# Retention in two chunks of 256 with a state between them, an earlier prologue, and softmax denominators behind the value products

## The chip, the cores and the metric

The kernel runs on one core of a Trainium2 chip. The metric is device time in microseconds (us) of one launch, on the slowest core, which here is the only one. A core has TensorE (PE, matrix products and transposes), VectorE (DVE), ScalarE (ACT), GpSimd (POOL), and DMA queues that SyncE (SP) and other engines issue. PE writes to PSUM, which the code takes in banks of 512 fp32 columns on 128 partitions.

## The reference, cut to what matters

One layer of a diffusion backbone runs over 128 context tokens and 512 latent tokens. One input projection feeds attention (8 heads, keys of 64 + 32, values of 64), retention (4 heads of 128) in both directions, and gates. The change concerns these two functions:

```python
def block(qs):                                   # _mla_attend
    s = einsum('bqhd,bkhd->bhqk', qn, k_nope) + einsum('bqhr,bkr->bhqk', qr, k_rope)
    p = softmax(s.astype(float32) * scale, axis=-1)
    return einsum('bhqk,bkhd->bqhd', p, v)

lg = log_sigmoid(decay_logit)                    # _retention_dir, chunks of C tokens
def step(S, inp):
    qc, kc, vc = inp
    sc = einsum('bihd,bjhd->bhij', qc, kc) * dmat            # decay lg*(i-j), j <= i
    intra = einsum('bhij,bjhe->bihe', sc, vc)
    cross = einsum('bihd,bhde->bihe', qc * q_dec, S)
    S_new = S * c_dec + einsum('bjhd,bjhe->bhde', kc * k_dec, vc)
    return S_new, intra + cross
```

The reference takes C = 64; the result doesn't depend on C but for rounding. Context starts from a zero state, and its final states are outputs; latents start from given states, and read all 640 keys in attention. The two directions of retention are added; a group norm per head, a scale and a SiLU gate follow.

## The kernel before, in words

Products with weights are made from two fp16 halves (high and low) of each operand, three products each. Attention and retention are in fp32, which PE works off as two instructions a product and one a transpose; the trace's groups count instructions.

**The input map** (the block in `c1`, lines 662 to 1177) makes the projection in 36 slabs of 128 output rows, `sl = 4q + b`. SP loads a slab's weights, ACT and DVE split them (`pre_head`, `pre_rest`, L282 and L288) some slabs ahead of PE, PE makes the slab's product (L306: 3 products, 8 rows of blocks, two halves of 320 tokens), and DVE (L1045) or, for gates from slab 20 on, ACT (a sigmoid, L880) takes it out of PSUM. At slab 20 ACT also does the SiLU of retention's gate (L873). Between the slabs each engine's `prepare(sl)` puts in side work, listed by slab: norms of the latents, queries `q_h`, keys `k_h`, values `v_all`. The bank pair `ps_n` serves this and is free from slab 27 on. Each engine works off its own list in order, waits on semaphores, and is written out by hand.

**Attention with retention** (the block in `c2`, from 1179) follows when all engines have met behind the map. Its work is in ten units. Units 0 and 1 are four heads of the context each; units 2 to 9 are one head of the latent queries each, in five slots `k` (`body(u, k, i)`). For a latent head: PE makes scores of 128 queries against 640 keys (`score`, L1582, into `ps_s`, two buffers), DVE takes the negated maximum (L1378), ACT the exponential from PSUM with its sum (L1290), DVE the sum's reciprocal (L1391) and scales the probabilities by it (L1398), PE transposes them (`turn_probs`, L1602, four per key tile, into `pt`), ACT (L1298) and DVE (L1386) take turns at copying them out, and PE multiplies with values (`attend`, L1620, into `po`, two column tiles). Scores run one unit ahead. `high` (ACT, L1304) and `low` (DVE, L1404) then split the sums straight from `po` into scaled fp16 halves; a unit's first value product waits for the last unit's `low`.

Retention fills units 3 to 6, one head each, with one piece a slot: keys of one tile (128 tokens) against all 512 latent queries (`ret_score`, L1646), a mask on DVE (L1443) by a decay table of 896 columns per head (`decay_logs`, L1414 and L1416), and in the next slot the values (`ret_values`, L1665) and the entering states (L1663), all in `ry`. Means and variances of the group norm are in units 5 to 9 (`mean_of`).

At the front of this block stand, once: the decay's logarithm, a chain of small DVE operations on 8 columns (L1462 to L1477); transposes of retention's values (`turn`, L1630, L1411); the context's scores (L1574), maxima (L1375) and scaled probabilities (L1396); the mask tables of head 0; a bound for retention's output (L1484, L1486); and the two output scales (`act_scale`, L152 and L140 to L143), each from a short PE sum (L1681, L628). The first value products wait for the scales:

```python
pe.wait_ge(s("att_scaled"), 1)
pe.wait_ge(s("ret_scaled"), 1)
attend(0)
```

At the end DVE splits the next stage's first weights (`lin.rest`, L288), then `low` of unit 9; the next stage's first product is L323.

## Time and profile before

| | |
|---|---|
| three runs | 2239.14, 2242.61, 2244.73 us |
| median | 2242.61 us |
| the profiled execution, its own time | 2247.16 us |
| its span in the profile | 2245.3 us |
| busy shares of the span: PE, DVE, ACT, POOL | 94%, 80%, 56%, 19% |
| the input map's last sigmoid starts | 347.07 us |
| first score of attention, first product behind it | 350.71 us, 529.24 us |

The span is what the hardware profiler saw between the first and the last instruction; the execution's own time has some 2 us around it. Times inside the profile count from the start of the span. A row's bracket tells how long the engine had been idle and on what it waited. The two stages that the change touches end within the first quarter of the span; behind them come the two branches' output products and the retrieval of experts.

### The profile page before, as it was taken

The numbers are of one execution on the slowest core, as the hardware profiler recorded it, in microseconds if no ns is written. First come the engines' busy times: TensorE is split into PE (matmuls) and PEld (weight loads), VectorE is DVE, ScalarE is ACT, GpSimd is POOL, SyncE is SP. The second block draws the span as 40 slices with busy tenths as digits, with TensorE's granted clock in tenths as the row PEclk, the third lists the DMA queues.
The fourth block names the chain that finished last, engine by engine and source line by source line (L and its number), as shares of the span: only waits on it lengthen the run. The fifth ranks groups of instructions, "written<-read, shape, count | busy, mean of one in ns | idle before, by whom it ended". The sixth has DMA issues, their size and how long they took to land. (4 is left out here: it accounts for less than half of the span.)

```text
span 2245.3 us, 33445 instructions
## 1 busy us (share of the span) xinstructions
PE 2121.4 (94%) x12006; PEld 1166.2 (52%) x12006; DVE 1803.1 (80%) x3656; ACT 1246.4 (56%) x1678; POOL 433.7 (19%) x408
## 2 busy tenths in 40 slices
PE   6999996988789999999999999999999999999997
PEld 4667674555556754445555554544444444444443
DVE  4466636776777757889999999945899999999999
ACT  4555763455667635624444447768465565565562
POOL 0011110000111300223323232410223223223220
PEclk7999997998999999999999999999999999999998
DMA  7885751005667844778989998895888788788772
GB/s 293 329 312 162 224 203 57 29 19 216 215 207 263 303 159 159 240 252 261 355 303 341 319 355 310 324 370 220 334 298 322 292 300 319 292 302 321 291 276 75
DMA packets 193675, 573.86 MB, mean 256 GB/s; under 512 B 18784, under 2 KB 52352, under 8 KB 186368
## 3 DMA queue, kind: packets, MB, share of 16 engines
q1 hardware_dynamic: 113872, 323.99, 42.0%
q0 software_dynamic: 48704, 173.04, 20.7%
q10 hardware_dynamic: 30960, 75.07, 8.6%
q8 instruction: 76, 1.25, 0.2%
q14 instruction: 63, 0.52, 0.1%
HBM read 455.03 MB, written 117.00 MB: 255 GB/s over the span
## 5 line engine op out<-in xcount | busy, mean ns | idle before, releaser
L306 PE MATMUL mrg_ps<-h_hi,lin_hi 128*128 128x512 f16 (+1 forms) x1376 | 462.0, 359 | 2.8 <-DVE h_lo L639 2.8
L306 PE MATMUL mrg_ps<-h_lo,lin_hi 128*128 128x512 f16 (+1 forms) x1376 | 462.0, 359 | 0.0
L306 PE MATMUL mrg_ps<-h_hi,lin_lo 128*128 128x512 f16 (+1 forms) x1376 | 461.7, 358 | 0.0
L288 DVE SCALAR_TENSOR_TENSOR lin_lo<-lin_raw,lin_wsc,lin_hi 128x1024 f16<-128x1024 f32 x132 | 169.2, 1282 | 147.2 <-ACT lin_hi L282 147.0
L2074 POOL DMA_INDIRECT row<-v_dram,picked x128 | 177.8, 1389 | 558.3 <-DVE acc L2716 437.0
L2138 POOL DMA_INDIRECT row<-u_rows_dram,picked x128 | 176.1, 1376 | 472.0 <-DVE dot_junk L2324 354.0
L282 ACT ACTIVATE lin_hi<-lin_raw,lin_wsc 128x1024 f16<-128x1024 f32 x132 | 151.1, 1146 | 198.7 <-DVE lin_wsc L143 155.0
L2586 PE MATMUL ps_w<-oh_turned,oh_buf 128*128 128x128 f16 x1024 | 224.3, 219 | 5.4 <-ACT region L2252 5.3
L306 PEld LDWEIGHTS mrg_ps<-h_hi,lin_lo 128*128 128x128 f16 x1376 | 135.3, 98 | 128.2 <-issue 1.4
L306 PEld LDWEIGHTS mrg_ps<-h_hi,lin_hi 128*128 128x128 f16 x1376 | 134.4, 98 | 120.4 <-issue 4.1
L2824 PE MATMUL y_ps<-region 128*128 128x512 f16 x512 | 194.7, 380 | 1.8 <-PEq L2078 1.8
L306 PEld LDWEIGHTS mrg_ps<-h_lo,lin_hi 128*128 128x128 f16 x1376 | 135.2, 98 | 117.7 <-issue 1.1
L2826 PE MATMUL y_ps<-region 128*128 128x512 f16 x512 | 194.8, 380 | 0.0
L2825 PE MATMUL y_ps<-region 128*128 128x512 f16 x512 | 194.6, 380 | 0.0
L2826 PE MATMUL y_ps<-lin_hi,lin_raw 128*128 128x512 f16 x512 | 194.0, 379 | 0.0
L2825 PE MATMUL y_ps<-lin_lo,lin_raw 128*128 128x512 f16 x512 | 194.0, 379 | 0.0
L2824 PE MATMUL y_ps<-lin_hi,lin_raw 128*128 128x512 f16 x512 | 194.0, 379 | 0.0
L2708 DVE SCALAR_TENSOR_TENSOR acc<-y_ps,vp_yinv,acc 128x512 f32<-128x512 f32 x248 | 182.0, 744 | 2.4 <-PE y_ps L2826 1.4
L2716 DVE SCALAR_TENSOR_TENSOR acc<-row,picked,acc 128x1024 f32<-128x1024 f32 x127 | 162.0, 1275 | 1.1 <-DMA row<-v_dram,picked 0.6
L2324 DVE SCALAR_TENSOR_TENSOR dot_junk<-row,h_tok 128x1024 bf16<-128x1024 f32 x128 | 156.0, 1219 | 4.8
L237 ACT ACTIVATE lin_junk<-lin_raw 128x1024 bf16<-128x1024 f32 x132 | 137.8, 1044 | 26.2 <-DMA lin_raw<-w_all_dram 25.8
L2220 ACT ACTIVATE activated<-mrg_ps,lin_pre_inv 128x512 f32<-128x512 f32 x64 | 44.0, 687 | 168.2 <-PE mrg_ps L306 168.2
(424 smaller groups left out, 4007.5 us busy)
## 6 DMA issues: line engine op xcount, KB each, us to landing
lin_raw<-w_all_dram SPq DMA_DIRECT2D x132, 512.0 KB, 6.1
act_scratch<-activated ACTq DMA_DIRECT2D x128, 256.0 KB, 4.5
wgt_scratch<-region ACTq DMA_DIRECT2D x64, 512.0 KB, 6.4
region<-v_dram SPq DMA_DIRECT2D x15, 2048.0 KB, 7.7
oh_buf<-v_dram SPq DMA_DIRECT2D x15, 2048.0 KB, 7.6
act_buf<-w_all_dram SPq DMA_DIRECT2D x38, 512.0 KB, 4.7
lin_hi<-split_scratch SPq DMA_DIRECT2D x64, 256.0 KB, 3.3
lin_lo<-split_scratch SPq DMA_DIRECT2D x64, 256.0 KB, 4.8
```

The costliest lines, as they stand in the source:

```text
L282: nc.scalar.activation(self.hi[b][:], self.raw[b][:], ACT.Copy, scale=self.wsc[:, self.col(b)]).then_inc(self.sem("head", b), 1)
L288: nc.vector.scalar_tensor_tensor(out=self.lo[b][:], in0=self.raw[b][:], scalar=self.wsc[:, self.col(b)], in1=self.hi[b][:], op0=ALU.mult, ...
L306: last = nc.tensor.matmul(self.ps[b % 2][:, half, 0:ts.stop - ts.start], w_[:, kc, :], x_[:, kc, ts], start=(j == 0 and kc == 0), stop=(j ...
L2074: nc.gpsimd.indirect_dma_start(out=row[j % NG][:], out_offset=None, in_=a["v"].rearrange("k (c d) -> (k c) d", d=D), in_offset=bass.Indire ...
L2138: nc.gpsimd.indirect_dma_start(out=row[j % NG][:], out_offset=None, in_=a["u_rows"], in_offset=bass.IndirectOffsetOnAxis(ap=rows0[:, j:j + ...
L2324: V.scalar_tensor_tensor(out=dot_junk[:], in0=row[j % NG][:], scalar=1.0, in1=h_tok[:], op0=ALU.mult, op1=ALU.mult, accum_out=dots[:, j:j ...
L2586: ins = nc.tensor.matmul(ps_w[half][:, j, :], o2[b][g][:, half, :, j], o1_t[b][:, half, j, :], start=(g == 0), stop=(g == 1))
L2708: ins = V.scalar_tensor_tensor(out=sums, in0=ps_y[q % YB][:, :], scalar=second.yinv[:, gp:gp + 1], in1=sums, op0=ALU.mult, op1=ALU.add)
L2716: ins = V.scalar_tensor_tensor(out=acc[:, 0, :], in0=row[j % NG][:], scalar=coef0[:, j:j + 1], in1=acc[:, 0, :], op0=ALU.mult, op1=ALU.add)
L2824: nc.tensor.matmul(out, hi, v_hi[:, c_, ds_], start=(c_ == 0), stop=False)
L2825: nc.tensor.matmul(out, hi, v_lo[:, c_, ds_], start=False, stop=False)
L2826: last = nc.tensor.matmul(out, lo, v_hi[:, c_, ds_], start=False, stop=(c_ == VG - 1))
```

## The change

Three things are changed, and no line behind the block in `c2`.

**Retention in two chunks.** The 512 latents are two chunks of 256. A piece is now the context, or a whole chunk (two key tiles against the chunk's 256 queries); a head has three pieces (`PARTS`), scored in slots 0, 1 and 3 and multiplied in slots 1, 2 and 4. The decay table has 512 columns. Forward, chunk 2 starts from `state_a`, backward, chunk 1 from `state_b`; both are made in unit 2: 16 transposes of keys (`turn_keys`), their decays on DVE (`key_decays`, four of 512 columns), products with values (`state_lat`), and eight additions of 128 columns (`state_new`). The context's states are two groups of four products now (`state_mm`), each copied at once.

**The prologue in the map.** The transposes, the decay's logarithm, the bound, the sums and the scales, the context's scores and maxima are in the map's `prepare` of slabs 18 to 35, with `ps_n` for the transposes and scores. `ps_n` is kept for attention, and `pt` and `po` are its two banks. One Exp of 8 columns stands ahead of the SiLU at slab 20 on ACT; `ksteps` is loaded at slab 26.

**Denominators behind the values.** Probabilities stay unscaled. `invert(u)` takes four reciprocals in one operation, PE's `spread` multiplies them, broadcast, with the identity into `rbc`, the other half of `po`'s bank; ACT copies them out (`keep_inverse`), and DVE multiplies sums, reciprocals and scale in one operation a half into `ov` (`normalise`). `high` and `low` work on a pair of heads from `ov`. A unit's first value product waits for `normed` of the unit before.

Where instructions move, first on **PE at the front of attention** (`hsum` and `ones` make the short sums; `lin_lo` holds turned probabilities, `v_flat` values). Before:

```order
L1602 MATMUL pt<-ident,proj 128x128 [waits weighed]
L1602 MATMUL pt<-ident,proj 128x128 x3
L1602 MATMUL pt<-ident,proj 128x128 [waits weighed,p_kept0]
L1602 MATMUL pt<-ident,proj 128x128 x3
L1681 MATMUL po<-hsum,ones 128x6 [waits exp]
L628 MATMUL po<-hsum,ones 128x4 [waits ret_bound]
L1615 MATMUL po<-lin_lo,v_flat 64x128 [waits p_kept0,ret_scaled,att_scaled]
L1615 MATMUL po<-lin_lo,v_flat 64x128 x3
L1615 MATMUL po<-lin_lo,v_flat 64x128 [waits p_kept1]
L1615 MATMUL po<-lin_lo,v_flat 64x128 x3
L1602 MATMUL pt<-ident,v_flat 128x128 [waits weighed,p_kept1]
```

and now, `ps_n` standing for `pt` and `po`:

```order
L1669 MATMUL ps_n<-ident,prob 128x128 [waits exp]
L1669 MATMUL ps_n<-ident,prob 128x128 x3
L1669 MATMUL ps_n<-ident,prob 128x128 [waits exp,p_kept]
L1669 MATMUL ps_n<-ident,prob 128x128 x3
L1681 MATMUL ps_n<-lin_lo,v_flat 64x128 [waits p_kept]
L1681 MATMUL ps_n<-lin_lo,v_flat 64x128 x3
L1696 MATMUL ps_n<-ident,v_flat 64x128 [waits inverted]
L1696 MATMUL ps_n<-ident,v_flat 64x128 x3
L1669 MATMUL ps_n<-ident,v_flat 128x128 [waits exp,p_kept]
```

The two sums and the waits for the scales are gone from this place, the transposes wait for the exponential alone, and the value products of unit 0 are followed by the spread (L1696).

**DVE at the same place**, where `lgw` is the logarithm's work area and `lin_raw` a mask table. Before:

```order
L1473 TENSOR_TENSOR lgw<-lgw 128x8 [waits dve2]
L1474 TENSOR_SCALAR lgw<-lgw 128x8 [waits dve2]
L1475 TENSOR_TENSOR lgw<-lgw 128x8 [waits dve2]
L1476 TENSOR_SCALAR lgw<-cols 128x8 [waits dve2]
L1477 SCALAR_TENSOR_TENSOR lgw<-lgw 128x8 [waits dve2]
L1481 TENSOR_TENSOR ksteps<-ksteps,lgw 128x8 [waits ret_ld,lg_done]
L1414 SCALAR_TENSOR_TENSOR lin_raw<-act_buf,lgw 128x896
L1416 SCALAR_TENSOR_TENSOR lin_raw<-act_buf,lgw,lin_raw 128x896 [waits dve2]
L1484 SCALAR_TENSOR_TENSOR hsum<-cols 128x4
L1486 TENSOR_TENSOR hsum<-hsum 128x4 [waits dve2]
L152 TENSOR_REDUCE hsum<-po 128x1 [waits ret_total,att_total]
L140 TENSOR_SCALAR hsum<-hsum 128x1 [waits dve2]
```

and now, from the block's first instruction:

```order
L1464 TENSOR_REDUCE v_flat<-ps_s 128x1 [waits s_mm] x2
L1476 RECIPROCAL v_flat<-v_flat 128x4 [waits exp] x2
L1464 TENSOR_REDUCE v_flat<-ps_s 128x1 [waits s_mm] x2
L1472 COPY lin_lo<-ps_n 128x512 [waits p_turned]
L1499 SCALAR_TENSOR_TENSOR lin_raw<-act_buf,v_flat 128x512 [waits ret_ld]
L1501 SCALAR_TENSOR_TENSOR lin_raw<-act_buf,v_flat,lin_raw 128x512 [waits dve2]
L1515 SCALAR_TENSOR_TENSOR lin_hi<-ckv,v_flat 128x512 [waits kst_exp]
L1515 SCALAR_TENSOR_TENSOR lin_hi<-ckv,v_flat 128x512
L1483 SCALAR_TENSOR_TENSOR proj<-ps_n,hscale,proj 128x256 [waits a_mm,inv_kept]
L1464 TENSOR_REDUCE v_flat<-ps_s 128x1 [waits s_mm]
```

The chain on `lgw`, the bound and the scales are gone; tables follow the maxima at once, and the first normalisation (L1483) stands behind two key decays (L1515).

**PE in a retention head** (unit 4, slots 1 and 2), where `rs` takes scores and `ry` values. Before:

```order
L1646 MATMUL rs<-proj 128x512 [waits ret_masked]
L1656 MATMUL ry<-lin_hi,rv_tok 128x128 [waits y_lat,ret_masked]
L1602 MATMUL pt<-ident,v_flat 128x128 [waits weighed,p_kept1]
L1602 MATMUL pt<-ident,v_flat 128x128
L1602 MATMUL pt<-ident,proj 128x128 x2
L1582 MATMUL ps_s<-k_all,x_t 128x320 [waits exp]
L1582 MATMUL ps_s<-k_all,x_t 128x320
L1646 MATMUL rs<-proj 128x512 [waits ret_masked]
L1663 MATMUL ry<-lin_hi,state 128x512 [waits qdec,y_ctx,ret_masked]
L1663 MATMUL ry<-lin_hi,state 128x512
L1665 MATMUL ry<-lin_hi,rv_tok 128x512
```

and now:

```order
L1739 MATMUL rs<-proj 128x256 [waits ret_masked]
L1739 MATMUL rs<-proj 128x256
L1752 MATMUL ry<-lin_hi,proj 128x128 [waits y_lat,ret_masked]
L1669 MATMUL ps_n<-ident,v_flat 128x128 [waits exp,p_kept]
L1669 MATMUL ps_n<-ident,v_flat 128x128
L1669 MATMUL ps_n<-ident,proj 128x128 x2
L1649 MATMUL ps_s<-k_all,x_t 128x320 [waits exp]
L1649 MATMUL ps_s<-k_all,x_t 128x320
L1761 MATMUL ry<-lin_hi,state 128x256 [waits qdec,y_ctx,ret_masked]
L1762 MATMUL ry<-lin_hi,ckv 128x256
L1764 MATMUL ry<-lin_hi,proj 128x256 x2
```

A piece of 512 columns has become two products of 256 into the two halves of `rs`; entering states are added by chunk (`ckv` holds `state_b`).

The diff, cut to its core:

```diff
 # input map, DVE, prepare(sl)
+if sl == 27:
+    decay_log()
+if 28 <= sl < 29 + NT:
+    k = sl - 28
+    dve.wait_ge(s("turned3"), k + 1)
+    nc.vector.tensor_copy(rv_tok[:, k, :] if k < NT else rk_tok, ps_n[:, k % 2, :]).then_inc(s("turned3_read"), 1)
...
+if sl == 31:
+    dve.wait_ge(s("att_total"), 1)
+    dve.wait_ge(s("ret_total"), 1)
+    act_scale(dve, link, 1, att_total, "att_scaled")
+    act_scale(dve, link, 2, ret_total, "ret_scaled")
+if sl == M_END - 1:
+    for u in range(CTX):
+        dve.wait_ge(s("ctx_scores"), u + 1)
...
 # input map, ACT, slab 20
+act.wait_ge(s("lg_abs"), 1)
+nc.scalar.activation(lgw[:, 1, :], lgw[:, 0, :], ACT.Exp, scale=-1.0).then_inc(s("lg_exp"), 1)
...
 # attention, ACT
+def keep_inverse(u):
+    act.wait_ge(s("spread"), u + 1)
+    nc.scalar.activation(inv_den, by_two(rbc), ACT.Copy).then_inc(s("inv_kept"), 1)
...
+def high(p):
+    act.wait_ge(s("normed"), 2 * p + 2)
+    nc.scalar.activation(out_of(h_hi, p), pair_of(ov[p % 2], p), ACT.Copy).then_inc(s("att_hi"), 1)
...
 # attention, DVE
+def invert(u):
+    dve.wait_ge(s("exp"), score_at(u, 3 if u >= CTX else 0) + 1)
+    V.reciprocal(rden[:, u, :], den[:, u, :]).then_inc(s("inverted"), 1)
...
+def normalise(u):
+    dve.wait_ge(s("inv_kept"), u + 1)
+    dve.wait_ge(s("a_mm"), turn_at(u + 1))
...
+    for half in (0, 1):
...
+        ins = V.scalar_tensor_tensor(out=by_two(dst), in0=by_two(po[rows, 0:256]), scalar=hscale[rows, 1:2],
+                                     in1=inv_den[rows], op0=ALU.mult, op1=ALU.mult)
+    ins.then_inc(s("normed"), 1)
...
 # attention, PE
 def attend(u, k=0):
-    pe.wait_ge(s(f"p_kept{n % 2}"), n // 2 + 1)
-    if u >= CTX and k == 0:
-        pe.wait_ge(s("att_lo"), u - CTX + 1)
+    pe.wait_ge(s("p_kept"), n + 1)
+    if k == 0 and u:
+        pe.wait_ge(s("normed"), u)
...
+def spread(u):
+    pe.wait_ge(s("inverted"), u + 1)
+    for j in ((0, 1, 2, 3) if u < CTX else (0, 2, 1, 3)):
+        half, c_ = (j % 2, j // 2) if u < CTX else (j // 2, j % 2)
+        last = nc.tensor.matmul(rbc[VD * half:VD * half + VD, P * c_:P * c_ + P],
+                                rden[:, u, j:j + 1].to_broadcast([P, VD]), ident[:],
+                                start=True, stop=True, tile_position=(0, VD * half))
+    last.then_inc(s("spread"), 1)
...
 def ret_score(i):
+    c0 = NCTX + CHUNK * (j - 1)
+    for k in range(CHUNK // P):
+        last = nc.tensor.matmul(rs[:, k * CHUNK:(k + 1) * CHUNK], proj[:, M_RK + h, c0 + k * P:c0 + k * P + P],
+                                proj[:, M_RQ + h, c0:c0 + CHUNK], start=True, stop=True)
...
 def ret_values(i):
-    for g in (0, 1):
-        ins = nc.tensor.matmul(ry[:, :], state[:, g, h, :], qdec[g][:], start=(g == 0), stop=False)
...
-    last = nc.tensor.matmul(ry[:, :], v, scm[i % 2][:, :], start=False, stop=(j == NT - 1))
+    nc.tensor.matmul(out, forward, qdec[0][:, cs], start=True, stop=False)
+    nc.tensor.matmul(out, backward, qdec[1][:, cs], start=False, stop=False).then_inc(s("ret_st"), 1)
+    for k in range(CHUNK // P):
+        last = nc.tensor.matmul(out, rv_tok[:, 1 + CHUNK // P * (j - 1) + k, hs],
+                                scm[i % 2][:, k * CHUNK:(k + 1) * CHUNK], start=False, stop=(k == CHUNK // P - 1))
...
```

## Rows read from the trace of the kernel before

**Rows 1.** The page, part 1: busy us, share of span, instructions.

```profile
PE 2121.4 (94%) x12006; PEld 1166.2 (52%) x12006; DVE 1803.1 (80%) x3656; ACT 1246.4 (56%) x1678; POOL 433.7 (19%) x408
```

**Rows 2.** Stretches: us, busy PE, PEld, DVE, ACT, POOL; PEclk, DMA share, GB/s.

```profile
300.00:350.00 50.00, 46.00 (x338) 32.92 (x338) 13.31 (x26) 20.37 (x26) 5.35 (x10) 0.99 0.42 151
402.00:426.00 24.00, 24.00 (x107) 14.16 (x106) 16.79 (x34) 10.69 (x22) 0.00 (x0) 1.00 0.07 23
500.00:529.00 29.00, 18.74 (x96) 10.96 (x94) 24.62 (x43) 19.38 (x31) 0.00 (x0) 0.85 0.00 1
```

**Rows 3.** Timeline of PE, start of attention: start, us, work, [idle before <-releaser].

```profile
350.71 2.05 PE L1574 MATMUL pt<-k_all,x_t 96*128 96x128 f32 x8 [3.68 <-PEq L662]
...
355.96 2.47 PE L1582 MATMUL ps_s<-k_all,x_t 96*128 96x320 f32 x8
...
375.24 0.59 PE L628 MATMUL po<-hsum,ones 128*128 128x4 f32 x2 [8.93 <-DVE hsum L1486]
...
379.46 0.69 PE L1602 MATMUL pt<-ident,v_flat 128*128 128x128 f32 x2
```

**Rows 4.** Timeline of DVE, start of attention.

```profile
368.65 0.16 DVE L1473 TENSOR_TENSOR lgw<-lgw 128x8 f32<-128x8 f32 x1
...
375.02 0.16 DVE L1486 TENSOR_TENSOR hsum<-hsum 128x4 f32<-128x4 f32 x1
```

**Rows 5.** Timeline of PE: starts of units 3, 4, 5, 8, 9 and next stage.

```profile
399.37 0.66 PE L1602 MATMUL pt<-ident,proj 128*128 128x128 f32 x4 [0.24 <-ACT lin_lo L1298]
...
416.96 0.39 PE L1602 MATMUL pt<-ident,v_flat 128*128 128x128 f32 x2
...
435.35 0.60 PE L1602 MATMUL pt<-ident,proj 128*128 128x128 f32 x4
...
494.42 0.41 PE L1602 MATMUL pt<-ident,v_flat 128*128 128x128 f32 x2 [3.52 <-DVE proj L1398]
...
514.63 0.65 PE L1602 MATMUL pt<-ident,proj 128*128 128x128 f32 x4
...
529.24 0.69 PE L323 MATMUL mrg_ps<-h_hi,lin_hi 128*128 128x320 f16 x2 [2.62 <-PEq L1179]
```

**Rows 6.** Timeline of PE, unit 4 and the start of unit 5's work.

```profile
418.57 1.08 PE L1620 MATMUL po<-lin_lo,v_flat 128*64 128x256 f32 x8
...
424.88 1.02 PE L1646 MATMUL rs<-proj 128*128 128x512 f32 x2
...
425.74 1.88 PE L1663 MATMUL ry<-lin_hi,state 128*128 128x512 f32 x4
...
429.93 1.52 PE L1620 MATMUL po<-lin_lo,v_flat 128*64 128x256 f32 x12
```

**Rows 7.** Timelines of ACT and PE in the input map; a sigmoid that ends it.

```profile
237.43 1.28 ACT L873 ACT_TABLE_LOAD   x1
...
254.69 0.16 PE L248 MATMUL win_tot<-lin_ssq,ones_h 128*128 128x4 bf16 x1 [0.28 <-ACT lin_junk L854]
...
347.07 0.80 ACT L880 ACTIVATE shared<-win_ps,lin_out_inv 128x640 f32<-128x640 f32 x1 [5.72 <-PE win_ps L306]
```

**Rows 8.** Groups by line and form, 347 to 529: busy us, mean ns | idle.

```profile
L1290 ACT ACTIVATE proj<-ps_s,v_flat 128x640 f32<-128x640 f32 x24 | 19.1, 794 | 35.2 <-DVE v_flat L1378 35.1
...
L1398 DVE TENSOR_SCALAR proj<-proj,v_flat 128x640 f32<-128x640 f32 x24 | 13.3, 553 | 0.9
...
L1298 ACT ACTIVATE lin_lo<-pt 128x512 f32<-128x512 f32 x21 | 12.4, 593 | 11.7 <-PE pt L1602 11.5
...
L1443 DVE SCALAR_TENSOR_TENSOR lin_hi<-rs,lin_raw 128x512 f32<-128x512 f32 x16 | 11.0, 686 | 4.4 <-PE rs L1646 4.4
...
L1404 DVE SCALAR_TENSOR_TENSOR h_lo<-po,hscale,h_hi 64x256 f16<-64x256 f32 x16 | 7.7, 483 | 2.3 <-ACT h_hi L1304 2.1
...
L1280 ACT ACTIVATE proj<-pt,v_flat 128x128 f32<-128x128 f32 x4 | 1.4, 367 | 1.3 <-DVE v_flat L1375 1.3
```

**Rows 9.** Timeline of DVE, unit 4: low halves.

```profile
425.24 0.98 DVE L1404 SCALAR_TENSOR_TENSOR h_lo<-po,hscale,h_hi 64x256 f16<-64x256 f32 x2 [0.47 <-ACT h_hi L1304]
```

More of the change, by code:

```diff
@@ L30 @@
 RET_SCALE = DK ** -0.5
+CHUNK = 256
 PH, TOPK = 8, 16
@@ L1165, in prepare @@
                                                      start=True, stop=True).then_inc(s("v_ps"), 1)
+                            if 27 <= sl < 28 + NT:
+                                k = sl - 27
+                                pe.wait_ge(s("v_read"), NALL // P)
+                                if k >= 2:
+                                    pe.wait_ge(s("turned3_read"), k - 1)
+                                for h in range(RH):
+                                    src = proj[:, M_RV + h, k * P:k * P + P] if k < NT else proj[:, M_RK + h, 0:P]
+                                    last = nc.tensor.transpose(ps_n[:, k % 2, h * P:h * P + P], src, ident[:])
+                                last.then_inc(s("turned3"), 1)
+                            if sl == 30:
+                                pe.wait_ge(s("att_hsq"), NALL // P)
+                                nc.tensor.matmul(att_total, ones[:], hsum[:, 1, 0:NALL // P], start=True, stop=True
+                                                 ).then_inc(s("att_total"), 1)
+                                total_pe(pe, "ret", ret_total, 2, RH, "bound", 1)
+                            if sl in (33, 34):
+                                u = sl - 33
+                                pe.wait_ge(s("turned3_read"), NT + u)
+                                for k in range(4):
+                                    h = 4 * u + k
+                                    last = nc.tensor.matmul(ps_n[:, u, k * P:k * P + P], q_h[0:QK, h, 0:NCTX], k_h[0:QK, h, 0:NCTX],
+                                                            start=True, stop=True)
+                                last.then_inc(s("ctx_scores"), 1)
                         def slab(q, b, left):
@@ new lines, in body @@
+                            if u == CTX and k == 2:
+                                state_out(0)
+                                state_out(1)
+                            if u == CTX and k == 4:
+                                state_new(0)
+                                state_new(1)
+                            if (n := piece_in(u, k, SCORES)) is not None:
+                                mask(n)
+                            h = u - CTX - 1
+                            if k == 1 and 0 <= h < RH:
+                                dve.wait_ge(s("ret_av"), PARTS * h + 1)
+                                V.tensor_copy(y_t[:, h, 0:NCTX], ry[:, 0:NCTX]).then_inc(s("y_ctx"), 1)
@@ L1530, in body @@
+                            if k == 3 and u % 2 == 0:
+                                low(u // 2 - 1)
+                            if (h := head_in(u, k, VAR + 1)) is not None:
                                 dve.wait_ge(s("gn_root"), h + 1)
@@ new lines, in turn_keys, with state_mm @@
+                        def turn_keys(j):
+                            if j >= 2:
+                                pe.wait_ge(s("kdec_lat"), j - 1)
+                            for h in range(RH):
+                                last = nc.tensor.transpose((rs, ry)[j % 2][:, h * P:h * P + P],
+                                                           proj[:, M_RK + h, NCTX + j * P:NCTX + j * P + P], ident[:])
+                            last.then_inc(s("rk_turned"), 1)
+                        def state_mm(g):
+                            pe.wait_ge(s("kdec"), 2)
+                            pe.wait_ge(s("kdec_lat"), 3 + g)
+                            for h in range(RH):
+                                cs = slice(h * DK, h * DK + DK)
+                                last = nc.tensor.matmul((rs, ry)[g][:, cs], kdec[g][:, cs], rv_tok[:, 0, cs], start=True, stop=True)
+                            last.then_inc(s("st_mm"), 1)
@@ new lines, in state_lat @@
+                        def state_lat(g):
+                            pe.wait_ge(s("st_read"), g + 1)
+                            for h in range(RH):
+                                cs = slice(h * DK, h * DK + DK)
+                                for j in (2 * g, 2 * g + 1):
+                                    last = nc.tensor.matmul((rs, ry)[g][:, cs], kdec_lat[j][:, cs], rv_tok[:, 1 + j, cs],
+                                                            start=(j == 2 * g), stop=(j == 2 * g + 1))
+                            last.then_inc(s("st_lat"), 1)
@@ L1669, in _ @@
-                        score(1)
-                        turn(0)
-                        turn(1)
-                        score(CTX, 0)
-                        score(CTX, 1)
-                        for k in range(2, NT + 1):
-                            turn(k)
-                        score(CTX, 2)
-                        score(CTX, 3)
+                            cs = slice(CHUNK * (j - 1), CHUNK * j)
+                            out = ry[:, cs]
+                            forward, backward = (state[:, 0, h, :], state_b[:, h, :]) if j == 1 else (state_a[:, h, :], state[:, 1, h, :])
@@ L1678, in _ @@
+                            last.then_inc(s("ret_av"), 1)
+                        for j in range(4):
+                            score(CTX, j)
                         turn_probs(0)
                         turn_probs(1)
-                        pe.wait_ge(s("exp"), CTX)
-                        nc.tensor.matmul(totals[:, 0:NALL // P], ones[:], hsum[:, 1, 0:NALL // P], start=True, stop=True
-                                         ).then_inc(s("att_total"), 1)
-                        total_pe(pe, "ret", totals[:, 8:8 + RH], 2, RH, "bound", 1)
```

491 lines of the change are left out of this document (239 added, 252 removed).

## The prediction

> **What bounds the kernel now.** I began with the page: TensorE (PE) is busy 94% of the span, far ahead of the other engines [rows 1]. That share is a mean over stages, and the change touches two of them: the input map, which ends at 347, and attention with retention, from 350.7 to the first product of the next stage at 529.2. So the stretches came next. In steady attention (402 to 426 us) PE is busy in all 24 us at a granted clock of 1.00, and VectorE (DVE) in only 16.8; from 500 on PE has holes, its clock is 0.85, and DVE works 24.6 of 29 us [rows 2]. The middle is bound by PE, the last units by a chain through DVE. Third came PE's timeline at the start of the stage: the first score is issued at 350.71, but the first transposes of unit 2 (the first head of the latent queries) come at 379.46, and one hole of 8.93 us ends on DVE's L1486 [rows 3]. DVE's timeline tells why: from 368.65 to 375.02 it does a polynomial of operations about 0.17 us long on 8 columns, and what the scale factors need queues behind them [rows 4]. Last, the units' starts: units 2, 3 and 4 take 19.9, 17.6 and 18.4 us, units 5 to 7 together 59.1, units 8 and 9 20.2 and 14.6 [rows 3, 5].
>
> **The change, term by term.** PE's prices first. In unit 4, two instructions of 512 columns take 1.02 us and four take 1.88, so one more costs 0.43 [rows 6]; four transposes take 0.60 and two 0.39, so one more costs 0.11 [rows 5]. A matmul in fp32 is two instructions, a transpose one; cost goes by columns.
>
> *Term 1, the input map gets longer: +6.2 us.* A slab there lasts 6.52 us (0.80 of sigmoid after 5.72 of waiting for PE [rows 7]), all of it PE, so what moves in is paid: 24 transposes, 16 instructions of context scores, 4 short totals, 44 x 0.11 = 4.8 us. DVE's part (six copies, two reductions, the polynomial) is hidden: it is busy in 13.3 of 50 us there [rows 2], and the weight splits queued behind its new waits run two slabs ahead of PE. Without that cover the polynomial alone is 5 us. SP's one more DMA, of 24 columns at slab 26, waits on something long done. ScalarE (ACT) gets an Exp at slab 20, ahead of its Silu. A table load takes 1.28 us there with no idle time before it [rows 7]; with the Exp itself that is 1.5 us. ACT is late there already, PE's total of slab 23 waited 0.28 us for it [rows 7], so I charge nearly all: 1.4. Bounds: 4.5 to 7.5. The Trainium skill (ScalarE: Activation LUTs, What ACT_TABLE_LOAD costs) adds a drain of about 1.4 us to every switch of tables; by it the term would be 7.6, but the trace's load follows the instruction before it directly.
>
> *Term 2, the start of the stage: -17.0 us.* The polynomial, the value transposes, the context maxima and the scale factors no longer stand in front. What is left is ACT's chain: a table load of 1.28 us [rows 7] from the first row of the stage, eight exponentials of 128 columns (0.37 each) to 354.9, two of 640 columns (0.8 and 0.1 for their sums) to 356.8; meanwhile two scores on PE (eight instructions in 2.47 us [rows 3]), one evacuation (0.59), two more exponentials [rows 8]: unit 2 starts at 361.5. If PE keeps the low clock of its first row (eight instructions of 128 columns in 2.05 us, twice the 0.11 [rows 3]), it is 364.5. I take 362.5, nearer to the first, since PE left that clock after 5 us in the old order: 17.0 earlier. Bounds: 15 to 18. DVE's tables arrive in time: six loads instead of eight.
>
> *Term 3, unit 2: -2.7 us.* In go 16 transposes of keys and 16 + 32 instructions of state products (64 x 0.11 = 7.0), context unit 1's values (0.9) and a spread (0.7, term 4). With five turns (2.2), four scores (4.3) and three value products (1.5 [rows 6]) PE has 16.6 us, DVE some 14. With half a us of waiting for the first normalisation it is 17.2 instead of 19.9. Bounds: 0 to -4.
>
> *Term 4, units 3 to 6: -8.8 us.* Per head the scores were 8 instructions of 512 columns and 2 of 128 (3.66 us), the values the same, the entering states 4 of 512 (1.72): 9.04. With chunks of 256 the scores are 8 of 256 columns and 2 of 128 (1.92), the values the same, the states 8 of 256 (1.71): 5.55, or 3.5 less. Against it stand the spread, 8 instructions of 128 columns in column tiles, and a wait. Eight value instructions of 256 columns in column tiles cost 1.08 us [rows 6]; half of that and the end of the pipe is 0.7 (bounds 0.5 to 1.0). DVE's mask of a whole chunk (0.69 [rows 8]) is wanted by PE one slot after its score: some 0.6 of waiting. So 2.2 a unit, four times. PE's work is then 5.55 + 2.2 + 4.3 + 2.6 + 0.7 = 15.4 us a unit. Bounds: 0 to -3 each.
>
> *Term 5, units 7 and 8: -4.5 us.* There DVE's chain decides: PE waited 3.52 us at 494.42 for L1398 [rows 5], the scaling of the probabilities. A unit has four of these, each a reciprocal and a scaling of 0.55 us [rows 8], 2.6 us with their starts, all in the chain; one reciprocal of four columns, 0.2, is left. The two normalising operations (0.48 each) take the place of the two low halves [rows 8]. Less 0.2 for the spread: 2.2 a unit. Bounds: 0 to -3.5 each.
>
> *Term 6, unit 9 and the end: +2.3 us.* Spread and a later variance: +0.6. At the end the last sums were split straight from PSUM, high on ACT, then low on DVE; now normalising (1.0) comes first, behind DVE's weight split, and the halves of a pair after it: +1.7. Bounds: 0 to +4.
>
> The sum is 6.2 - 17.0 - 2.7 - 8.8 - 4.5 + 2.3 = **-24.5 us**. The profiled execution took 2247.16 us, so it would take 2222.7; it lies 4.6 above the median of the three runs, 2242.61, so against the median I say **2218 us**. Behind 529 nothing is edited: the next stage starts when this one ends, its first weights loaded, and moves up whole.
>
> **Rivals.**
> *A, the handover through one bank keeps the units as long as they are.* The sums of values and the spread reciprocals share a bank, and the first value product of a unit waits until DVE has normalised the last unit; that waits for ACT's copy of the reciprocals, which stands behind an exponential. Behind the waiting product queue PE's retention scores. Today a unit's first value product starts at 429.93 [rows 6], and DVE's last reading of the old sums is over at 426.2 [rows 9]; a unit shorter by 2.2 leaves 1.5. That speaks against it; for it, that ACT and DVE take everything in order. If units 3 to 8 stay as long as they are, terms 4 and 5 go and the gain is 11.2: 2231. The Trainium skill (PSUM — Partial Sum Buffer, PSUM bank collisions raise a hardware error) has two engines never in the same part of a bank at once, with software to order them: by that rule these waits have to stand, and the sum would be A's wherever they come last. No row of before shows the new chain.
> *B, slower: PE falls to its low clock, 1.2 GHz.* If the shorter work makes holes in units 3 to 5 like those after 500 (0.85 [rows 2]), so many that the clock stays low, their 47 us of PE work double: 24.5 gained, 47 lost, 2265. It decides from 24.5 / 15.4 = 1.6 units at that clock on. For it: this stage's first rows run at half speed. Against: the holes I count are under 1 us, and 402 to 426 is at 1.00.
> *C, the map takes more.* If the polynomial and the copies make PE wait in the slabs, it loses a further 5 and 6 x 0.7 us: 15.3 left, 2227. For it: DVE's copies now stand between PE's transposes. Against: DVE's idle time.
> *D, everything at its good end:* terms 1 to 5 at 4.5, -18, -4, -12 and -7 make 34: 2208.
>
> **How the numbers follow.** The forecast has 0.62, A 0.14, C 0.09, D 0.10, B 0.05. Leaving out no more than 2 in 10, the range goes from 2205, D with the scatter of the runs, to A, 2232. A measurement of this kernel can tell 0.3%, 6.7 us. A with terms 1 to 3 at their bad ends keeps only 5, so half of A counts as the same; the other half, the forecast, C and D are faster: 0.88, 0.07, and B's 0.05 slower.
>
> **What would show it.** The map's last sigmoid some 6 us later, with one more table load near slab 20; 12 us from the first score to unit 2's first transposes instead of 28.8; units 16 to 17 us apart while retention runs, with PE's clock at 1.00; no pair of reciprocal and scaling on DVE; the next stage's first product 24 us earlier. Wrong would be: units still 18 us long with PE waiting for the normalisation (A), a clock below 0.9 in the middle (B), slabs of the map well over 7 us (C).

## The result, and the profile after

| | before | changed |
|---|---|---|
| median (4 runs each) | 2243.09 us | 2218.14 us |
| range | 2239.14 to 2244.73 | 2215.53 to 2221.55 |
| the profiled execution, its own time | 2247.16 us | 2221.55 us |

The ratio is 0.9892, 95% interval 0.988 to 0.9904: 1.1% faster, and 2218 was forecast. One launch of the kernel before, among those beside the first experiments, took 9719 us, and no ratio counts it. Where the time went is read from PE's timeline, which answers to [rows 3, 5]. First the page's busy times (answering [rows 1]), then the starts on PE's timeline of the changed kernel:

```profile
PE 2110.5 (95%) x12150; PEld 1174.3 (53%) x12150; DVE 1781.8 (80%) x3590; ACT 1240.2 (56%) x1677; POOL 433.1 (20%) x408
```

```profile
352.50 4.61 PE L1649 MATMUL ps_s<-k_all,x_t 96*128 96x320 f32 x8 [3.71 <-PEq L674]
357.59 4.64 PE L1649 MATMUL ps_s<-k_all,x_t 96*128 96x320 f32 x8 [0.48 <-ACT v_flat L1382]
...
366.72 0.69 PE L1669 MATMUL ps_n<-ident,v_flat 128*128 128x128 f32 x2
...
383.71 0.60 PE L1669 MATMUL ps_n<-ident,prob 128*128 128x128 f32 x4
...
399.74 0.38 PE L1669 MATMUL ps_n<-ident,v_flat 128*128 128x128 f32 x2
...
451.93 0.60 PE L1669 MATMUL ps_n<-ident,prob 128*128 128x128 f32 x4
...
485.44 0.60 PE L1669 MATMUL ps_n<-ident,prob 128*128 128x128 f32 x4
...
501.77 0.69 PE L324 MATMUL mrg_ps<-h_hi,lin_hi 128*128 128x320 f16 x2 [3.92 <-PEq L1268]
```

The first row starts attention, the third unit 2, then come units 3, 4, 7, 9 and the next stage. Unit 3 lasts 16.03 us, and no row of a first value product (L1686) has idle time before it. Stretches of the same trace (columns as in [rows 2]), the front of attention in steps of 5 us, then units 3 and 8:

```profile
352.00:357.00 5.00, 4.50 (x8) 2.52 (x8) 0.82 (x1) 4.53 (x19) 0.00 (x0) 0.50 0.71 216
357.00:362.00 5.00, 4.52 (x9) 2.75 (x9) 1.80 (x4) 1.42 (x4) 0.00 (x0) 0.50 0.31 115
362.00:367.00 5.00, 4.31 (x27) 3.23 (x26) 2.87 (x5) 2.15 (x5) 0.00 (x0) 0.50 0.00 0
...
383.71:399.74 16.03, 15.68 (x95) 11.69 (x93) 11.54 (x22) 6.09 (x14) 0.00 (x0) 1.00 0.04 6
...
467.40:485.44 18.04, 15.22 (x72) 9.42 (x73) 12.19 (x18) 15.15 (x27) 0.00 (x0) 0.81 0.00 1
```

PE works 15.68 of unit 3's 16.03 us at full clock, so it bounds that unit. At the front its granted clock is 0.50 (1.2 GHz) for 15 us, while PE is busy 4.3 to 4.5 of each 5 us. The groups that replace the scaling of [rows 8], from 352 to 502:

```profile
L1490 DVE SCALAR_TENSOR_TENSOR proj<-ps_n,hscale,proj 64x256 f32<-64x256 f32 x16 | 7.7, 483 | 1.4 <-ACT proj L1394 0.9
L1696 PE MATMUL ps_n<-ident,v_flat 128*64 128x128 f32 x80 | 6.6, 289 | 1.4 <-DVE proj L1490 1.4
...
L1476 DVE RECIPROCAL v_flat<-v_flat 128x4 f32<-128x4 f32 x10 | 1.6, 165 | 0.0
```

**One part of the gap is chance.** In the first traces the changed kernel is ahead already at a short total of the map (in the expectations: of slab 22), before any edited work stands on PE. That row is at 233.45 there, and in the kernel before at

```profile
238.59 0.17 PE L248 MATMUL win_tot<-lin_ssq,ones_h 128*128 128x4 bf16 x1
```

The repeated traces below reach it at 235.03 (changed) and 235.19 (before), so the lead is not the change's. All traces below are measured from this row on. The table holds differences of starts on PE's timeline, in us: from that total to the first score of attention, to the first transposes of unit 2 ("front"), the units, and the sum to the next stage's first product. The medians in the table were taken in several series; each ratio below is to launches of the kernel before in the same series, whose medians are 2240.07 to 2241.33 us.

| trace | map | front | unit 2 | 3 to 6 | 7, 8 | 9 | sum | median of runs |
|---|---|---|---|---|---|---|---|---|
| before | 112.1 | 28.8 | 19.9 | 77.0 | 38.3 | 14.6 | 290.7 | 2243.09 |
| before, again | 112.1 | 28.8 | 19.0 | 77.0 | 36.6 | 14.8 | 288.3 | 2238.52 (one run) |
| changed | 119.1 | 14.2 | 17.0 | 68.2 | 33.5 | 16.3 | 268.3 | 2218.14 |
| changed, again | 117.6 | 12.4 | 16.8 | 68.2 | 33.3 | 18.0 | 266.3 | 2219.68 |
| five pieces | 117.7 | 12.2 | 19.7 | 77.7 | 34.3 | 16.3 | 278.0 | 2234.55 |
| same, tables spread | 119.2 | 14.2 | 13.8 | 77.7 | 34.2 | 16.4 | 275.5 | 2228.07 |
| scaled probabilities | 119.0 | 14.6 | 17.9 | 69.4 | 37.3 | 14.6 | 272.8 | 2228.54 |
| prologue at the front | 112.2 | 24.1 | 17.2 | 68.2 | 33.6 | 16.3 | 271.6 | 2224.40 |
| spread twice | 119.0 | 15.1 | 16.9 | 70.0 | 34.3 | 16.8 | 272.0 | 2222.18 |
| sigmoid for Exp | 116.0 | 14.2 | 17.0 | 68.2 | 33.5 | 16.3 | 265.3 | 2219.35 |
| gate store not awaited | 115.4 | 12.0 | 16.8 | 68.2 | 33.3 | 16.4 | 262.1 | 2216.93 |
| and exponentials reordered | 115.4 | 11.3 | 16.9 | 68.2 | 33.5 | 16.3 | 261.5 | 2215.53 |
| four edits together | 114.1 | 10.9 | 16.8 | 68.2 | 33.3 | 17.4 | 260.7 | 2209.63 |
| and the hole filled | 114.2 | 8.8 | 16.8 | 68.2 | 33.7 | 15.7 | 257.3 | 2209.34 |

Where the granted clock fell, and for how long, differs from trace to trace, unedited ones too, and with it the columns map, front, unit 2, 7, 8 and 9 move by up to 1.9 us; only units 3 to 6 repeat within 0.1. By these parts the change is worth 20.0 to 24.3 us (two traces of each kernel); the medians say 24.95 and, beside the repeated run, 2240.07 - 2219.68 = 20.4.

### The profile page after: what moved, and what is told of

Same layout as the page of the kernel before. It is cut to its first block and busy times, and to the rows that moved or that the text cites. A ratio compares the mean times of both kernels' runs of the same rounds, so it can differ in the third digit from the quotient of the medians.

```text
span 2219.6 us, 33667 instructions
## 1 busy us (share of the span) xinstructions
PE 2110.5 (95%) x12150; PEld 1174.3 (53%) x12150; DVE 1781.8 (80%) x3590; ACT 1240.2 (56%) x1677; POOL 433.1 (20%) x408
## 5 line engine op out<-in xcount | busy, mean ns | idle before, releaser
L238 ACT ACTIVATE lin_junk<-lin_raw 128x1024 bf16<-128x1024 f32 x132 | 137.8, 1044 | 24.9 <-DMA lin_raw<-w_all_dram 24.3
```

## The experiments

**The changed kernel again**, unedited.

> The changed kernel once more, unedited, to see what varies between executions. Theory: the 5.1 us by which its first profile was ahead of the kernel before already at slab 22 of the input map, where nothing is edited, are scatter of the granted clock in the first 90 us, so that this profile reaches that slab at another time; and the low clock of the first 15 us of attention (eight score instructions in 4.61 us) is there again. Time 2215 to 2222 us. Rival: the lead is an effect of the change (memory placed differently) and is there again, within 1 us; the low clock at the start was chance, and unit 2's first transposes come 11 to 12 us after the first score instead of 14.2.

Measured: 2219.68 us, ratio to before 0.9907 (0.9893 to 0.9922). The total comes at 235.03, 1.6 us later than in the first trace. The front's low clock is there again, over the first 9.5 us instead of some 15, so unit 2 starts 12.4 us behind the first score and not 14.2. Mixed: the fall of the clock came again, how long it lasts is chance.

**The kernel before again**, unedited, one look.

> The kernel before once more, unedited, for a second trace. Theory: its first profile was 3.5 to 5 us behind all others at slab 22 of the map by chance (low clock in the first 90 us); this one reaches that slab's total at 233 to 236 us like the changed kernels, and takes 290 to 291 us less... from there to the next stage's first product the same 290.6 us as in the first profile, within 1.5. Rival: the lag belongs to the kernel before, and the total comes at 238 to 239 again.

```profile
235.19 0.17 PE L248 MATMUL win_tot<-lin_ssq,ones_h 128*128 128x4 bf16 x1
```

The first trace's lag of 3.4 us here was scatter. The stretch behind it is 288.3, a little below what was expected: unit 2 took 19.0 us instead of 19.9, at a granted clock of 0.81 and not 0.73, and unit 8 took 18.6 instead of 20.2, at 0.82 and not 0.75. Unit 7 takes 18.04 us in both traces, though PE's wait at its end, the 3.52 us that term 5 started from [rows 5], is here

```profile
490.12 0.41 PE L1602 MATMUL pt<-ident,v_flat 128*128 128x128 f32 x2 [1.87 <-DVE proj L1398]
```

and PE is busy for longer at a lower clock (0.91). So DVE's chain, and not PE, sets that unit's length.

**Only the chunks undone.**

```diff
-W = CHUNK // P * CHUNK
+W = NLAT + 384
...
-    PARTS = 1 + NLAT // CHUNK
-    PIECES = RH * PARTS
+    PIECES = RH * NT
...
+for g in (0, 1):
+    ins = nc.tensor.matmul(ry[:, :], state[:, g, h, :], qdec[g][:], start=(g == 0), stop=False)
```

> Only the chunks undone: retention in five pieces a head with tables of 896 columns, as before; the prologue stays in the map and the denominators behind the values. Theory (terms 3 and 4): each of units 3 to 6 gets longer by 3.5 us of products, less 0.6 of waiting for the mask, so 2.9, 11.6 in all; unit 2 loses 16 transposes and 32 state instructions, 5.2 us; net +6.4, about 2224.5 us, and unit 2 lasts 12 us, units 3 to 6 about 19. Rival: what unit 2 takes on outweighs what the heads save (the mask wait is as long as the saving), and the time stays within 2 us of the changed kernel.

Measured: 2234.55 us, ratio to before 0.9971 (0.9959 to 0.9983), 10 us above the theory's 2224.5; by the table 11.7 us are lost against the repeated run. Units 3 to 6 grow by 9.5, as the theory has it within 2.1; but unit 2, which should have become 5 us shorter, becomes 2.9 longer, though PE has less to do in it. Groups of DVE in unit 2 of this run:

```profile
L1490 DVE SCALAR_TENSOR_TENSOR lin_raw<-act_buf,v_flat,lin_raw 128x896 f32<-128x896 f32 x4 | 4.6, 1152 | 0.1
L1488 DVE SCALAR_TENSOR_TENSOR lin_raw<-act_buf,v_flat 128x896 f32<-128x896 f32 x4 | 4.5, 1137 | 0.0
```

Four mask tables of 896 columns are made here: 9.1 of the 17.3 us that DVE is busy in this unit. That called for the next run.

**Five pieces, but the tables of heads 1 to 3 made in units 3 to 5**, as in the changed kernel.

```diff
-if u == CTX and k < 3:
-    decay_logs(k + 1)
+if k == 2 and 0 < u - CTX < RH:
+    decay_logs(u - CTX)
```

> The run with five pieces once more, but with the mask tables of heads 1 to 3 made one a unit in units 3 to 5, where the chunked kernel makes them, instead of all in unit 2. Theory: of the 11.6 us that undoing the chunks cost, some 6 are the tables' place: unit 2, where DVE worked 17.25 of 19.71 us and 9.1 of these on tables of 896 columns, falls to 13 to 14 us, PE's own work; units 3 to 5 stay at 18 to 20 us or grow by less than 1 each, so that about 6 us of the 11.6 remain, 2224 to 2228 us in time. Rival: DVE has no room in units 3 to 5 for 2.3 us more each, unit 2's gain is lost there, and the time stays that of the five pieces, 2230 to 2235 us.

Measured: 2228.07 us, ratio to before 0.995 (0.9934 to 0.9967). Unit 2 falls from 19.7 to 13.8 us, and units 3 to 5 don't grow at all. So in unit 2 the place of the tables is worth 5.9 us beside five pieces, and the chunked kernel pays 3.1 of it back for the keys and states; in units 3 to 6 the chunks' smaller products gain 9.5.

**Only the denominators undone.**

```diff
+last = V.tensor_scalar(prob[u % 2][j], prob[u % 2][j], rden[:, u, j:j + 1], None, ALU.mult)
...
-pe.wait_ge(s("exp"), score_at(u, 3 if u >= CTX else 0) + 1)
+pe.wait_ge(s("weighed"), score_at(u, 3 if u >= CTX else 0) + 1)
...
-spread(u - 1)
```

> Only the denominators undone: DVE scales the probabilities slot by slot, transposes wait for that, no spread, halves straight from the sums; chunks and the early prologue stay. Theory (by terms 3 to 6): the spread costs PE 0.54 us in each of the units 0 to 6, where PE is the bound, so 3.8 us come back; units 7 and 8 get 2.2 us longer each, the end gets 1.7 shorter: -1.1 us in all, about 2217 us, the same as the changed kernel. Rival: with units of 16 us the pairs of reciprocal and scaling (2.6 us a unit) stand in the chain that sets units 2 to 6 too, and each gets 1 to 2 us longer: 2222 to 2228 us.

Measured: 2228.54 us, ratio to before 0.9939 (0.9922 to 0.9955). The time is nearest to the rival's, but neither came out whole. Units 7 and 8 are 3.8 us longer, the end 1.7 shorter, as the theory says; units 3 to 5 don't change (49.1 against 49.2 us), so the rival's longer units aren't there, but neither is the 0.5 us a unit that PE should save. PE is busy in 47.64 of these 49.12 us, against 48.13 of 49.17: it saves 0.5 us of the 1.3 that three spreads cost in the run that doubles them (0.44 each), and idles 0.4 more; the rest is open. Unit 2 is 0.9 longer, unit 6 1.2. In unit 8's start the old wait is back:

```profile
473.09 0.41 PE L1660 MATMUL ps_n<-ident,v_flat 128*128 128x128 f32 x2 [3.52 <-DVE proj L1479]
```

In the changed kernel PE's wait at the same place is shorter, and no longer for DVE:

```profile
467.40 0.41 PE L1669 MATMUL ps_n<-ident,v_flat 128*128 128x128 f32 x2 [1.98 <-ACT proj L1382]
```

By the table the denominators are worth 4.5 us against the first changed trace and 6.5 against the second; the first is the like one, since the clock fell in the map and at the front in both. By the medians they are worth 8.9 to 10.4; why that is more than the traces show stays open.

**Only the move undone:** the prologue at the front again.

```diff
-if sl == 27:
-    decay_log()
...
+score(0)
+score(1)
+turn(0)
+turn(1)
 score(CTX, 0)
```

> Only the move undone: the polynomial, the transposes, the context's scores and maxima, the bound and the output scales stand at the front of attention again, in the old order; chunks and denominators as in the changed kernel. Theory (terms 1 and 2 as the profile measured them): the map gets 6.9 us shorter, the first transposes of unit 2 come 28 us after the first score instead of 14.2, so +7 us net, about 2225 us. Rival: a good part of the shorter start came with the denominators, since the scaling of the context's probabilities is gone from DVE's front: unit 2 then starts 22 to 24 us after the first score, and the time is 2219 to 2221 us.

Measured: 2224.40 us, ratio to before 0.9928 (0.9915 to 0.9941). The map takes the 112.2 us that it takes in the kernel before, the front 24.1. So of the front's shortening from 28.8, 4.7 us came with the other parts (nearer to the rival, while the time is nearer to the theory's 2225), and the move itself gives 9.9 to 11.7 there for 5.4 to 6.9 in the map; by the sums it is worth 3.3 to 5.3. The three parts undone one by one cost 11.7, 6.5 and 5.3 us against the repeated run, 23.5 in all, of the 22.0 to 24.3 by which that run is ahead of the two traces of before; against the first changed trace they cost 9.7, 4.5 and 3.3, 17.5 of 20.0 to 22.3. By the medians they cost 14.9, 8.9 and 4.7, 28.5 of 20.4. So how far the parts overlap isn't settled.

**The spread made twice.**

```diff
-for j in ((0, 1, 2, 3) if u < CTX else (0, 2, 1, 3)):
+for j in 2 * ((0, 1, 2, 3) if u < CTX else (0, 2, 1, 3)):
```

> PE makes each spread of the reciprocals twice, into the same place. Theory: a spread costs its 0.54 us of PE and nothing else, since the handover through the bank has slack; where PE is the bound (units 2 to 6) each unit is 0.5 us longer, in units 7 to 9 about the same or 0.5: +3 to +4 us, 2222 to 2224, and no first value product waits for the normalisation. Rival (A): the chain spread, copy, normalisation, first value product is what ends last; each unit grows by more than the 0.54, by 1 to 2 us, with a wait ahead of the first value product: 2227 or more.

```profile
388.09 1.04 PE L1696 MATMUL ps_n<-ident,v_flat 128*64 128x128 f32 x16
```

Measured: 2222.18 us, ratio to before 0.9911 (0.9894 to 0.9929). Eight more instructions make the row 0.43 us longer (0.61 in the changed kernel), units 3 to 6 grow by 0.44 each, and none of their first value products waits. Rival A is out: the handover through one bank has slack.

**A sigmoid in place of the exponential.** In the changed kernel ACT's timeline shows at slab 20 one more table load, directly behind the work before it, and PE's next total waits for ACT 1.91 us (0.28 before [rows 7]), and PE falls to half speed behind that (0.72 us for two products, not 0.43):

```profile
232.39 1.28 ACT L887 ACT_TABLE_LOAD   x1
233.68 0.21 ACT L887 ACTIVATE v_flat<-v_flat 128x8 f32<-128x8 f32 x1
233.91 1.28 ACT L890 ACT_TABLE_LOAD   x1
...
251.17 0.16 PE L249 MATMUL win_tot<-lin_ssq,ones_h 128*128 128x4 bf16 x1 [1.91 <-ACT lin_junk L869]
...
251.83 0.72 PE L307 MATMUL win_ps<-h_hi,lin_lo 128*128 128x320 f16 x2
```

```diff
-nc.scalar.activation(lgw[:, 1, :], lgw[:, 0, :], ACT.Exp, scale=-1.0).then_inc(s("lg_exp"), 1)
+nc.scalar.activation(lgw[:, 1, :], lgw[:, 0, :], ACT.Sigmoid, scale=-1.0).then_inc(s("lg_exp"), 1)
...
-link(V.tensor_scalar(lgw[:, 2, :], lgw[:, 1, :], 2.0, None, ALU.add))
+link(V.tensor_scalar(lgw[:, 2, :], lgw[:, 1, :], -1.0, 2.0, ALU.mult, ALU.add))
```

> The decay's logarithm is made from a sigmoid instead of an exponential: s = sigmoid(-|x|) on ACT behind the gate of slab 24, and s/(2-s) where e/(e+2) stood, the same number. So ACT loads one table less at slab 20. Theory (term 1): the wait of PE's total at slab 23 falls from 1.9 us to the 0.3 to 0.4 it has without the load, and from there to the end of the map everything is 1.5 us earlier (a further 1.4 where a fall of the clock followed that wait); time 1.5 us below the changed kernel, 2217 to 2218. Rival: ACT catches up a slab later anyway and the wait only moves: nothing gained at the map's end, 2219 to 2220.

```profile
251.67 0.17 PE L249 MATMUL win_tot<-lin_ssq,ones_h 128*128 128x4 bf16 x1 [0.30 <-ACT lin_junk L869]
```

The wait is down to 0.30 and the map 1.6 us shorter than in the repeated run, 3.0 shorter than in the first. The median, 2219.35 (ratio 0.9902, 0.9886 to 0.9917), cannot tell so little.

**The gate's store not awaited.** The 3.7 us hole ahead of attention is in both kernels. SP waits at the map's end for ACT's last store to land; here that wait moves into attention.

```diff
-for b in range(4):
+for b in range(3):
     sp.wait_ge(s(f"gate_st{b}"), 16 * (nq - gq))
...
+sp.wait_ge(s("lin_gate_st3"), 16 * (nq - gq))
 sp.wait_ge(s("st_read"), 2)
```

> SP no longer waits at the end of the map for the last gate's store to land; it waits for it inside attention, and ACT does before it first overwrites that memory. Theory: the hole of 3.7 us in front of attention, in this kernel as in the one before, is 0.8 us of sigmoid, 0.35 of issue, 2.2 of that store and 0.3 of the meeting of the engines; it shrinks to 1.5 us, and with so short a hole PE does not fall to 1.2 GHz: the first eight score instructions take 2.4 us instead of 4.6, the first transposes of unit 2 come 9 us after the first score instead of 12.4 to 14.2. Together 5 to 6 us: 2213 to 2215. First rival: the clock falls all the same, only the 2.2 us are won: 2216 to 2218. Second rival: something else ends the hole (another engine arrives as late), nothing is won.

```profile
351.44 2.39 PE L1652 MATMUL ps_s<-k_all,x_t 96*128 96x320 f32 x8 [1.66 <-PEq L674]
...
356.53 4.11 PE L1652 MATMUL ps_s<-k_all,x_t 96*128 96x320 f32 x8 [2.70 <-ACT v_flat L1385]
```

The hole is 2.05 us shorter. The first scores run at full speed, but then PE waits for ACT, and the second eight run at half speed: the front shrinks only to 12.0, and the first rival is right. Measured: 2216.93 us, ratio to before 0.9885 (0.9866 to 0.9904).

**And two exponentials of unit 2 put between the context's.**

```diff
-for u in range(CTX):
-    exponent(u)
...
+exponent(0)
 for j in (0, 1):
     exponent(CTX, j)
+exponent(1)
```

> The kernel that doesn't wait for the gate's store, and ACT does the first two exponentials of unit 2's scores between those of the context's two units instead of behind both. Theory: the 2.70 us in which PE waited for ACT there, and the fall to 1.2 GHz behind it, go: PE waits about 1 us, the second eight score instructions take 2.4 us instead of 4.1, and unit 2's first transposes come 8 us after the first score instead of 12; 4 us less than that kernel, 2212 to 2214 us. Rival: ACT's chain (table load, eight exponentials of the context, two evacuations) sets the start whatever their order: 11 to 12 us again, 2216 to 2218.

```profile
350.94 2.80 PE L1655 MATMUL ps_s<-k_all,x_t 96*128 96x320 f32 x8 [1.66 <-PEq L674]
354.53 4.64 PE L1655 MATMUL ps_s<-k_all,x_t 96*128 96x320 f32 x8 [0.79 <-ACT v_flat L1385]
```

PE's wait goes from 2.70 to 0.79 as expected, and the clock falls all the same, now ahead of that wait (the first eight take 2.80 us, not 2.39): the front is 11.3 us. So that wait was not what brought the clock down. Measured: 2215.53 us, ratio to before 0.988 (0.9861 to 0.9899), not to be told from the run without the reordering.

**The four edits together**, the fourth being the last normalisation ahead of DVE's weight split.

```diff
-lin.rest(dve, Q_UP, 0)
 normalise(UNITS - 1)
+lin.rest(dve, Q_UP, 0)
 low(UNITS // 2 - 1)
```

> The changed kernel with four edits together: the sigmoid in place of the exponential, the gate's store not awaited, the exponentials reordered, and at the end of attention the last normalisation ahead of DVE's weight split. Theory: 1.6 + 2.1 + 4 + 0.6 us, 8 us below the changed kernel, 2210 to 2212 us, below both kernels by more than their scatter. Rival: the shorter stages only make PE fall to its low clock elsewhere, and 3 us or less is left: 2215 or more.

Measured: 2209.63 us, ratio to before 0.9857 (0.984 to 0.9875), 8.5 us below the changed kernel's first median and 10.1 below the repeated one. The fourth edit gives the 0.6 us that were expected of it, if unit 9 is compared where unit 8's clock is alike: 18.0 us in the repeated run and 17.4 here, with unit 8 at 1.00, and 16.3 in the first changed trace and 15.7 in the next run, with unit 8 at 0.81.

**And the hole filled with eleven transposes.**

```diff
+for _ in range(11):
+    nc.tensor.transpose(ps_cond[:, 0:P], ident[:], ident[:])
```

> The kernel with the four edits, and PE makes eleven transposes of the identity, whose results nobody reads, behind the map's last product, while ACT still takes that product out. Theory: the low clock at the front of attention follows the 1.66 us hole; with 0.5 us of hole left all sixteen score instructions run at 2.4 GHz, some 2.4 us for each eight instead of 8.1 for all, and unit 2's first transposes come 8 us after the first score instead of 10.9: 3 us less than the four edits, 2206 to 2208 us. Rival: the clock falls for another reason than the hole (the waits and the smaller work behind it); the sixteen scores take 7 to 8 us again, the time is 2209 to 2211.

PE's timeline of this run, and one stretch, 350 to 355, first of the run without the transposes and then of this one:

```profile
348.45 2.39 PE L1660 MATMUL ps_s<-k_all,x_t 96*128 96x320 f32 x8 [0.46 <-PEq L674]
...
352.04 2.42 PE L1660 MATMUL ps_s<-k_all,x_t 96*128 96x320 f32 x8 [1.20 <-ACT v_flat L1391]
...
357.23 0.41 PE L1683 MATMUL ps_n<-ident,v_flat 128*128 128x128 f32 x2
```

```profile
350.00:355.00 5.00, 4.80 (x10) 2.72 (x11) 1.74 (x3) 3.88 (x12) 0.00 (x0) 0.62 0.92 297
```

```profile
350.00:355.00 5.00, 3.70 (x16) 2.19 (x14) 2.86 (x5) 4.34 (x22) 0.00 (x0) 1.00 0.89 310
```

With 0.46 us of hole the clock stays at 1.00, though PE still waits 1.20 us for ACT, and the front is 8.8 us: in these traces the fall follows the hole ahead of the stage (three traces with 1.66 us of hole and a fall, one with 0.46 and none). One trace is little for that: in the map, behind PE's wait of 1.72 to 2.10 us for ACT at 250 to 254, the clock fell in four traces and stayed at 1.00 in four others, the repeated run's among them. The sum is 3.4 us below the run without the transposes, of which the front makes 2.1 and unit 9 1.7; the median, 2209.34 (ratio 0.9863, 0.9846 to 0.9879), shows no difference and is the rival's, so what these transposes are worth is not settled by times.

## Why the prediction was right

| term | forecast | changed - before, first traces | with the repeated run of the change |
|---|---|---|---|
| 1, map | +6.2 | +6.9 | +5.5 |
| 2, front | -17.0 | -14.5 | -16.4 |
| 3, unit 2 | -2.7 | -2.9 | -3.1 |
| 4, units 3 to 6 | -8.8 | -8.8 | -8.8 |
| 5, units 7 and 8 | -4.5 | -4.7 | -5.0 |
| 6, unit 9 and end | +2.3 | +1.7 | +3.4 |
| sum | -24.5 | -22.3 | -24.3 |

Against the second trace of the kernel before, term 3 is -2.0 to -2.2, term 5 -3.1 to -3.3 and the sum -20.0 to -22.0; the forecast lies at the far end of what the traces show.

*Terms 3 to 5* held within their bounds because each was PE's own work summed from rows, or a chain read off the row that waited on it: 15.4 us were counted for units 3 to 6 with 0.6 of waiting, and PE's row of unit 3 has 15.68 busy and 0.35 idle. Unit 2 came out as counted too: 16.6 us of PE work were forecast, and PE is busy in all of its 17.0 us. What the terms did not see is which part of the change earned them. For unit 2 the sum spoke of PE alone, while the old unit was stretched by DVE's tables of heads 1 to 3, which the change makes in units 3 to 5. In the trace of before ACT's exponential of a table waits for DVE, ACT's copy of turned probabilities stands behind it, and PE waits for that copy:

```profile
390.48 0.95 ACT L1309 ACTIVATE lin_raw<-lin_raw 128x896 f32<-128x896 f32 x1 [2.41 <-DVE lin_raw L1416]
...
391.33 0.58 ACT L1298 ACTIVATE lin_lo<-pt 128x512 f32<-128x512 f32 x1
...
391.97 0.69 PE L1602 MATMUL pt<-ident,v_flat 128*128 128x128 f32 x2 [3.20 <-ACT lin_lo L1298]
```

Term 5's 2.2 us a unit are borne out by unit 7 (18.04 to 15.47); unit 8 gives 2.2 to 2.4 against the first trace of before and 0.5 to 0.8 against the second.

*Term 1.* Its PE part was 4.8; the measured rest of the map is 117.6 - 112.1 = 5.5, of which the wait for ACT is 1.6 (1.91 against 0.28 [rows 7]). The other 3.9 are the 4.8 less 0.9, because a wait of 1.14 us that the kernel before has at its total at 301.03 is 0.27 now: inserted PE work had filled an existing hole, which the term left out. Before, and then changed:

```profile
301.03 0.16 PE L248 MATMUL win_tot<-lin_ssq,ones_h 128*128 128x4 bf16 x1 [1.14 <-ACT lin_junk L854]
```

```profile
298.94 0.16 PE L249 MATMUL win_tot<-lin_ssq,ones_h 128*128 128x4 bf16 x1 [0.27 <-ACT lin_junk L869]
```

The extra 1.4 of the first trace is a fall of the clock (0.73 from 250 to 254 us) behind the 1.91 us wait, gone in the repeated run, which has the same wait. The drain of 1.4 us that the Trainium skill (ScalarE: Activation LUTs, What ACT_TABLE_LOAD costs) adds to every switch, which would have made the term 7.6, has no row here: the load starts at 232.39, where the row before it ends.

*Term 2* is the step that was mis-sized: with the change's first trace it measures 14.5, just outside its bounds of 15 to 18, with the second 16.4, inside them. It rested on PE leaving its low clock 5 us into the stage, as in the old order. In the new order it stays at 0.50 for 9.5 to 15 us, and sixteen score instructions take 4.61 + 4.64 us instead of the 2.39 + 2.42 of the last run. So unit 2 starts 12.4 to 14.2 us behind the first score, where the term had 11.8. The chain through ACT that the term was built on is there, but was hidden under PE; it appears only when the clock holds, in the last run: 8.8 us. The pieces that the term names add up to 8.5 us, to 359.2 and not to 361.5; the 2.3 us between have no row, and they hid part of the clock's cost.

*Term 6* lies within its bounds, and moves with the clock (14.6 to 14.8 us in the kernel before, 16.3 and 18.0 in the changed one).

*Rivals.* A: no first value product of units 3 to 6 waits, and a doubled spread costs its own 0.44 us. B: the clock is 1.00 in units 3 to 6; it falls at the front and from unit 8 or 9 on, where it fell before too. C: no row of PE in the map waits for the polynomial or the copies. D fell short in each of its terms.

That the forecast of 2218 met the median of 2218.14 to the microsecond is luck: the traces give 20 to 24 us, the medians 20 to 25.

## What to carry to other kernels

When a change bundles several parts, sum each stretch as the bounding engine's own work plus one named wait, and check the other engines' work in the old stretch too: what freed unit 2 was not the new arithmetic but tables that moved out of it, as the two runs with five pieces show. Compare traces from a row that nothing edited can have moved; here 5 us of the first gap were ahead of it. A stage that starts behind a hole of its bounding engine can run its first work at half speed, here for 9.5 to 15 us, so sum its start at both clocks, and look at what that engine did just before.
